# Expert picks of the own tokens: activations gathered up to 248 ahead, rows from block 176 at three per block, six expert blocks loaded early, two-column final norm

**Trace summary.** One profiled execution on the slowest core, in us unless ns is written; L12 is line 12 of the kernel. 1 busy time (PEld: TensorE's weight loads), 2 busy tenths in 40 slices (PEclk: granted clock), 3 DMA queues, 4 the chain that ended last, 5 costly groups with the idle time before them and its releaser, 6 DMA issues.

```text
span 3616.7 us, 49058 instructions
## 1 busy us (share of the span) xinstructions
PE 3411.4 (94%) x18442; PEld 2863.7 (79%) x18442; DVE 2357.4 (65%) x4264; ACT 1146.6 (32%) x2180; POOL 1784.7 (49%) x1334
## 2 busy tenths in 40 slices
PE   8999999999999999999999998888889988898898
PEld 5666647779988888888999998888878776677786
DVE  2333222521199999668899856655658877887896
ACT  2222112221133333367777632222222222222222
POOL 0000000011145555477634467777768888888751
PEclk9999989999999999999999999999999999999999
DMA  6000113011144444447869798888889988998994
GB/s 224 0 0 0 68 47 126 30 53 42 36 149 140 149 140 141 146 136 207 248 205 280 239 337 306 298 275 293 301 295 330 320 305 298 320 320 302 343 369 157
DMA packets 396630, 720.90 MB, mean 199 GB/s; under 512 B 188192, under 2 KB 206120, under 8 KB 395368
## 3 DMA queue, kind: packets, MB, share of 16 engines
q1 hardware_dynamic: 158696, 411.44, 32.4%
q0 software_dynamic: 90112, 268.76, 21.6%
q10 hardware_dynamic: 147600, 37.75, 4.7%
HBM read 598.47 MB, written 120.34 MB: 199 GB/s over the span
## 4 chain that ended last, share of the span: by engine, by line
PE 74%; POOL 16%; issue 5%; DMA 2%; DVE 1%; ACT 1%; SPq 0%; ACTq 0%; DVEq 0%; POOLq 0%
PE ps L1347 47%; PE ps L470 13%; POOL own_act L1746 8%; PE ps L1695 5%; POOL rows_a L1760 4%; POOL rows_c L1760 3%; PE ps L1387 2%; POOL row_d L1760 1%; PE ps L1363 1%; PE ps L464 1%; DMA xres<-x 1%; ACT uh L1405 1%; PE ps L542 1%; PE ps L1099 0%; PE ps L486 0%
## 5 line engine op out<-in xcount | busy, mean ns | idle before, releaser
L1347 PE MATMUL ps<-xdh,uh 128*128 128x288 f32 x2304 | 691.5, 300 | 63.9 <-issue 51.7
L1746 POOL DMA_INDIRECT own_act<-hidden_of_own_tokens,where x512 | 624.2, 1219 | 163.9 <-issue 152.4
L1347 PE MATMUL ps<-xdl,uh 128*128 128x288 f32 x2304 | 687.8, 299 | 0.0
L1347 PE MATMUL ps<-xdh,ul 128*128 128x288 f32 x2304 | 687.5, 298 | 0.0
L1347 PEld LDWEIGHTS ps<-xdh,uh 128*128 128x128 f32 x2304 | 441.7, 192 | 71.6 <-issue 57.2
L1760 POOL DMA_INDIRECT rows_a<-v_w,where x275 | 359.3, 1306 | 260.8 <-DVE own_acc L1818 190.0
L1818 DVE SCALAR_TENSOR_TENSOR own_acc<-rows_a,own_act,own_acc 128x1024 f32<-128x1024 f32 x275 | 353.1, 1284 | 163.5 <-DMA rows_a<-v_w,where 156.9
L1347 PE MATMUL ps<-xoh,uh 128*128 128x512 f32 x1152 | 452.7, 393 | 4.9 <-issue 4.7
L1347 PE MATMUL ps<-xol,uh 128*128 128x512 f32 x1152 | 449.1, 390 | 0.0
L1347 PE MATMUL ps<-xoh,ul 128*128 128x512 f32 x1152 | 448.4, 389 | 0.0
L1497 POOL TENSOR_TENSOR ul<-ur,uh 128x1024 fp32r<-128x1024 f32 x102 | 265.1, 2599 | 368.5 <-ACT uh L1405 368.5
(11 more groups left out here) (276 smaller groups left out, 6155.5 us busy)
## 6 DMA issues: line engine op xcount, KB each, us to landing
ur<-u_t SPq DMA_DIRECT2D x171, 512.0 KB, 4.4
vr<-v_w SPq DMA_DIRECT2D x128, 512.0 KB, 5.7
u_third<-u_t SPq DMA_DIRECT2D x85, 512.0 KB, 4.6
gates<-gs ACTq DMA_DIRECT2D x9, 4096.0 KB, 31.6
hidden_after_gelu<-hid_f SPq DMA_DIRECT2D x128, 288.0 KB, 4.8
act_in<-hidden_after_gelu SPq DMA_DIRECT2D x128, 288.0 KB, 6.0
gate_in<-gates SPq DMA_DIRECT2D x128, 288.0 KB, 6.9
hidden_of_own_tokens<-hid_o SPq DMA_DIRECT2D x128, 256.0 KB, 2.2
```

The source lines that it names most:

```text
L1347: i = nc.tensor.matmul(ps[:, h_bank(g, k), 0:w], lhsT, rhs, start=(m == 0), stop=(m == len(parts) - 1))
L1746: e.indirect_dma_start(own_act[:, t, c:c + 1], None, hid_own, bass.IndirectOffsetOnAxis(ap=where[:, t, 1, c:c + 1], axis=0), element_offse ...
```

**Starting point.**

| what | value |
|---|---|
| median of 3 runs | 3629.38 us (3620.75 to 3630.78) |
| the profiled execution, own time | 3618.55 us |
| its span in the profile | 3616.7 us |
| PE busy | 3411.4 us, 94% |
| DVE busy | 2357.4 us, 65% |
| POOL busy | 1784.7 us, 49% |
| ACT busy | 1146.6 us, 32% |

**Reference program.**

```python
def peer_ffn(x, g, w_q, keys, e_u, e_v):       # per block of tokens xt
    q = (xt @ w_q).reshape(PEER_BLOCK, PEER_HEADS, 2, PEER_HALF)
    s = einsum('thpc,hpnc->thpn', q, keys)
    s1, i1 = top_k(s[:, :, 0], 16); s2, i2 = top_k(s[:, :, 1], 16)
    cand, cidx = all 256 sums, all 256 expert numbers
    sc, pos = top_k(cand, 16); eidx = take_along_axis(cidx, pos)
    gate = softmax(sc)
    act = gelu(einsum('thkd,td->thk', e_u[eidx], xt))
    return einsum('thk,thkd->td', gate * act, e_v[eidx])
...
y = rms_norm(h + peer, norm_final_g)
```

**Change tried.**

- The activations: before, 56 of them ahead of the rows (three per block from block 148), then one with each row. Now five per block from block 148, 248 in all before the rows of the later blocks, then by a table `ACTS_BY`: 5 for 9 rows, later 10 for 9 rows, until all 512 are there (at row 371 or so). The part of activations that is multiplied with its gates at once is 128 in place of 32.
- The rows: the first in block 176 (before: 160), still one per block up to 198, then three per block (before: 11 in four blocks). 233 are due in the first pass (before: 231).
- The loads of expert blocks 4 and 5 are placed in blocks 220 and 221 of the first pass (before: behind it).
- The final norm keeps its square sums, and its factors, in two columns that alternate.

```diff
-EARLY = [TURN, TURN + 1, TURN + 10, TURN + 11]
+EARLY = [TURN, TURN + 1, TURN + 10, TURN + 11, TURN + 20, TURN + 21]
-ACTS = 32
-LEAD = 56
+ACTS = HK
+LEAD = 248
+LEAD_EACH = 5
-FIRST_ROWS = OWN_READY + 12
+FIRST_ROWS = OWN_READY + 28
...
-    return early + late * 11 // 4
+    return early + late * 3
...
+ACTS_BY = [min(PICKY * HK, max(LEAD + (i + 1) * 5 // 9, 3 * HK + (i + 1 - 2 * HK) * 10 // 9)) for i in range(PICKY * HK)]
...
     def h_pool(e):
...
             if OWN_READY <= g:
-                for i in range(3 * (g - OWN_READY), 3 * (g - OWN_READY) + 3):
+                for i in range(LEAD_EACH * (g - OWN_READY), LEAD_EACH * (g - OWN_READY + 1)):
                     if i < LEAD:
                         act_fetched(e, i)
+                        acts += 1
             while rows < rows_due(g + 2):
-                picked_fetched(e, rows)
+                row_fetched(e, rows)
                 rows += 1
+        for i in range(acts, LEAD):
+            act_fetched(e, i)
+        acts = LEAD
+        for i in range(rows):
+            for k in range(acts, ACTS_BY[i]):
+                act_fetched(e, k)
+            acts = max(acts, ACTS_BY[i])
         for i in range(rows, PICKY * HK):
-            picked_fetched(e, i)
+            row_fetched(e, i)
+            for k in range(acts, ACTS_BY[i]):
+                act_fetched(e, k)
+            acts = max(acts, ACTS_BY[i])
...
-            need(e, "y_rstd", i)
+            need(e, "y_rstd", i - 1)
...
-            nc.scalar.activation(ysq[0:p, :], whole(t)[0:p, :], ACT.Square, accum_out=ssq[0:p, 0:1]).then_inc(sem("y_ssq"), 1)
+            nc.scalar.activation(ysq[0:p, i % 2, :], whole(t)[0:p, :], ACT.Square, accum_out=ssq[0:p, i % 2:i % 2 + 1]).then_inc(sem("y_ssq"), 1)
...
-            need(e, "y_scaled", i)
-            rsqrt_mean(ch, ssq[0:p, 0:1], rst[0:p, 0:1], 1.0 / D, p, 0, 1).then_inc(sem("y_rstd"), 1)
+            need(e, "y_scaled", i - 1)
+            rsqrt_mean(ch, ssq[0:p, i % 2:i % 2 + 1], rst[0:p, i % 2:i % 2 + 1], 1.0 / D, p, i % 2, i % 2 + 1).then_inc(sem("y_rstd"), 1)
...
-            for b in range(QUAD, PK):
+            for b in range(len(EARLY), PK):
                 expert_in(b)
```

More of the change, by code:

```diff
@@ L298, in hymba_step_kernel @@
     gate_in = sb("gate_in", [128, 2, TD])
+    at_vh0 = cursor[0]
     vh0 = sb("vh0", [128, QUAD, D], F32R)
@@ L348, in hymba_step_kernel @@
     yo = sb("yo", [128, 2, D])
-    ysq = sb("ysq", [128, D])
+    ysq = sb("ysq", [128, 2, D])
+    assert cursor[0] <= at_vh0
     ps = nc.alloc_psum_tensor("ps", [128, 8, 512], F32)
@@ L1491, in h_act @@
                 operand_high(e, 1)
-            if g - 4 in EARLY:
+            if g - 4 in EARLY[:QUAD]:
                 expert_high(e, EARLY.index(g - 4))
@@ L1509, in h_pool @@
     def h_pool(e):
-        rows = 0
+        rows = acts = 0
         for g in range(GATE1):
@@ L1661, in h_dve @@
                 dense_split_low(e, g + 2)
-            if g - 2 in EARLY:
+            if g - 2 in EARLY[:QUAD]:
                 expert_gated(e, EARLY.index(g - 2))
-            if g - 6 in EARLY:
+            if g - 6 in EARLY[:QUAD]:
                 expert_low(e, EARLY.index(g - 6))
@@ L1761, in row_fetched @@
                              bass.IndirectOffsetOnAxis(ap=where[:, t, 0, c:c + 1], axis=0)).then_inc(sem(f"row_in_{ROW_LANE[i]}"), 16)
[L1763 to L1766, removed]
     def o_pool(e, ch):
@@ L1828, in scaled_out @@
             e.wait_ge(sem(f"y_out_{i % 2}"), i // 2 * 16)
-        nc.vector.scalar_tensor_tensor(yo[0:p, i % 2, :], whole(t)[0:p, :], rst[0:p, 0:1], fgain[0:p, :],
+        nc.vector.scalar_tensor_tensor(yo[0:p, i % 2, :], whole(t)[0:p, :], rst[0:p, i % 2:i % 2 + 1], fgain[0:p, :],
                                        op0=ALU.mult, op1=ALU.mult).then_inc(sem("y_scaled"), 1)
@@ L2045, in expert_in @@
                     for k in range(2):
-                        sp.wait_ge(sem(f"hid_out_{k}"), (PK + QUAD) // 2 * 16)
+                        sp.wait_ge(sem(f"hid_out_{k}"), (PK + len(EARLY)) // 2 * 16)
                 if b >= 2:
```

**Predicted.** GpSimd's issue rate of gathers was taken to bound the kernel from 2,065 to 3,420 us. Terms of 50 + 50 - 20 + 3 = 83 us, taken as 70, gave 3,560 us, range 3,520 to 3,605 us.

**Outcome.** New time over old: 0.9746, so faster.

| | before | after |
|---|---|---|
| median of 3 runs | 3629.38 us | 3534.58 us (3528.51 to 3540.92) |
| span of the profiled execution | 3616.7 us | 3532.8 us |
| last matmul of the first pass | 2666.5 us | 2633.3 us |
| end of the output pass | 3599.8 us | 3517.6 us |

The ratio is 0.9746, with a 95% interval of 0.9709 to 0.9782: the change makes the kernel 2.5% faster, 95 us by the medians, 84 us between the two profiled executions. Of these 84 us, 4.7 us lie before the first gather (1,719.4 us of the span before, 1,714.7 after), where the change does nothing: the matmuls of the own tokens already begin at 754.3 and 749.3 us, and in the six kernels of the experiments, which are the same up to there, at 752.1 to 755.0 us.

The account below looks back on a forecast made before the run.

Parts of the forecast that it names:

- GpSimd's time per gather sets the pace, not the DMA engines: From 2,065 to 3,420 us, GpSimd's issue rate of gathers bounds the kernel; an output-pass gather takes about 1.3 + 0.3 us.
- About 190 activations moved to before 2,130 us: The change moves about 190 gathers of activations to before 2,130 us, where GpSimd has room.
- Output pass, 50 us: 25 of 32 quads are slow before, 11 to 12 after; 13 quads gain about 4 us each: 50 us.
- First pass, 50 us: Some 70 blocks of the first pass gain 0.7 us each, with 4.7 gathers per block for 5.5: 50 us.
- a standstill of 20: TensorE stands still an estimated 20 us while GpSimd issues about 38 activations between block 192 and row 19.
- A block needs 6.7 us of GpSimd's time: In the first pass, 4.7 gathers per block in place of 5.5 need 6.7 us of GpSimd.
- The floor of 6.8 us per block from DMA at 345 GB/s: In the first pass, a block's three rows, load and store are 2.3 MB, estimated at 6.8 us at 345 GB/s.
- The final norm, 3 us: At the kernel's end, the changed final norm gives back about 3 us of its chain.
- The way to the other side: GpSimd behind in blocks 176 to 192, TensorE stalled 60 us or more before row 19: 3,645 us; slower had chance 0.05.
- The reserve from 83 to 70 us: The sum of 83 us was taken as 70, since VectorE, DMA and TensorE are all near their limits there.

**Why the prediction was right.**

The kernel became 95 us faster, and the main cause is GpSimd's time. It issued two gathers, a row and an activation, for each pick in the late part of the kernel; now it issues 90 activations fewer in the output pass (135 in place of 225) and, per block of the late first pass, 4.7 gathers in place of 5.5. What such gathers cost is seen with those of activations from number 96 on left out of the old kernel: 3426.5 us in place of 3628.3, with TensorE waiting for 15 us in all from 2,060 us on, where it waited for 149. The forecast was 70 us, 3,560 us in a range of 3,520 to 3,605; the measured median is 3,534.6 us. The mechanism and the time held. Several terms of the sum did not, and that their errors nearly cancelled is luck. Point by point:

- *GpSimd's time per gather sets the pace, not the DMA engines.* Right, and shown in the main. Beside the run just named: with 406 loads of as many small packets put back on the sync engine's queue it took 3430.5 us, so packets of that kind are not the cost. With small multiplications of GpSimd in the place of the gathers, 2.1 to 2.6 us each and no DMA, it took 3905.0 us; with ones and a drain, 4.2 us together, 4744.2 us. That the gathers' own packets, on their own queue, add nothing beside GpSimd's time was not isolated.
- *About 190 activations moved to before 2,130 us.* The count was too high: 104 were issued by then before, 260 after, so 156. What the sum rested on was the other count, activations in the output pass, and that fell from 225 to 135, with the last one at row 371 or so as the forecast had it.
- *Output pass, 50 us, from 25 slow quads (of 112 matmuls each) that become 11 to 12.* The total was right, 49.0 us, in part by luck. The count of slow quads after was right: 12, from 2,741 to 3,109 us, and behind them 16 quads in 408 us, 25.5 us each. Before there were 23 of 30.0 us. But the 12 that are left take 30.7 us (they now hold ten activations for nine rows), and all quads but the first give 38.8 us. The other 10.2 us come in the first quad (38.3 us before, 28.1 after), which the forecast had not counted: with the loads of expert blocks 4 and 5 put back behind the first pass (and the final norm as before) that quad took 39.7 us, and with them early but the burst left out 27.8. In return the first pass was about 7 us longer with the loads in it, by the two profiles, so that the whole kernel gained no more than some 3 us by them.
- *First pass, 50 us less a standstill of 20.* The net was right (28.5 us for 30), both terms were too small. The last 73 blocks took 7.63 us each before and 6.71 after, 67 us. The forecast's gain of 0.7 us per block does not follow from its own figures, 7.75 us before and 6.8 after, which give 0.95. The standstill is 35.4 us, and with the slower blocks right behind it 38 us: the burst of 38 activations ahead of the row of block 195, about 47 us at 1.25 us each, kept VectorE waiting for 43 us, and TensorE had work for only some 8 us of them, where an estimate of 20 us had it working through more than half. With these 38 activations left out, the changed kernel took 3495.4 us, 39 us less, and the standstill was gone.
- *A block needs 6.7 us of GpSimd's time.* It came out so, 6.71 us, but by a price per gather that is not fixed. From 2,300 to 2,500 us a gather took 1.15 us and 0.3 to the next in the changed kernel, and 1.04 + 0.3 without the burst, where a block took 6.35 us.
- *The floor of 6.8 us per block from DMA at 345 GB/s.* Wrong as a floor. The changed kernel's blocks take 6.74 us at 364 GB/s from 2,300 to 2,500 us, but without the burst they take 6.35 us at 380 GB/s, with TensorE full. So the 345 (the row of the last stretch has 349) was the demand of one stretch and no limit of the engines. The 2.3 MB were a little low too: three rows and the load of 512 KB and the store of 288 KB are 2.39 MB.
- *The final norm, 3 us.* What follows the output pass fell by 1.7 us; with it and the two early loads put back, the kernel took 3537.7 us, which can't be told from 3534.6.
- *The way to the other side: GpSimd falls behind before the burst, and TensorE stalls for 60 us or more.* It did not. From 1,770 to 2,065 us, with five activations per block, TensorE was busy throughout in both kernels (2,263 matmuls in each), and VectorE waited for no row there.

The reserve from 83 to 70 us, made because VectorE, DMA and TensorE were thought near their limits, was not needed. A small part of the 84 us between the two profiles, 4.7 us, lies before anything that was changed; the same code differs by as much from one profiled kernel to the next. And of the 84 us, 34 are TensorE's busy time, 3411.4 us before and 3377.5 after for the same matmuls, with a mean granted clock of 0.973 and 0.981; the forecast did not name it.

**What to carry to other kernels.**

Count the instructions that a helper engine must issue per unit of the main engine's work, and multiply by duration plus gap: where the product comes near that unit's time, as here with 30 us for a quad, moving instructions to where the engine is idle can pay even if every other engine looks busier. When work is moved ahead, look at what stands behind it in the same queue: a burst in front of one row that another engine waits for cost 39 us, beside the 95 gained. Split the measured gain by stage and by unit before calling a term right: 10 us of the output pass came from two loads that had been given nothing. A DMA rate read off a stretch that something else paces is what was asked for, and no ceiling.

**What the runs showed of the hardware.**

- GpSimd's gathers took longer when VectorE was at work beside them. While VectorE stood still for 43 us, they took 0.94 to 0.95 us each, with 0.3 us between. That the DMA engines were less busy in this standstill is not the reason: in the kernel before, where they were 0.9 busy, the 97 gathers from 2,120 to 3,420 us during which VectorE ran nothing took 0.95 us at the most, while the 214 from 2,675 us on that instructions of VectorE with two inputs from SBUF covered for 0.9 of their time or more took 1.43 us in the mean and up to 4.04 us. The seven small multiplications did the same: 1.22 us while VectorE waited, and 4.20 us while it ran two additions of a row and a subtraction back to back, all with two tensors from SBUF. The Trainium skill, "SBUF — State Buffer", section "Who interferes with whom", says that a VectorE instruction with two SBUF inputs contends with a GpSimd instruction that reads SBUF. The multiplications read SBUF, and their durations agree; what part of a gather is held up, no run here shows.
- With a drain of GpSimd behind a gather and five small multiplications, 3.2 us passed before the next gather; with seven and no drain, 0.16 us.
- The DMA engines moved 367 to 380 GB/s over hundreds of microseconds at a busy share of 0.98 to 1.00 (367 to 374 from 2,650 to 3,250 us in the old kernel without its late gathers of activations, 380 from 2,300 to 2,500 us in the changed kernel without the burst), while TensorE was full at a granted clock of 1.00 (2.4 GHz).
- The granted clock of TensorE was lower behind its standstill of 35 us: 0.57 from 2,129.5 to 2,135 us of the changed kernel, with 27 matmuls in those 5.5 us, and 1.00 in the next 5 us, with 40. Before the standstill, from 2,065 to 2,094 us, it was 1.00.
